# Low-rank norm within the projections; expert sum joined tile by tile with the next norm and with the output store

**Trace summary.** The page is one execution under the profiler, slowest core; times in us unless marked ns, Lnnn a source line. Parts: engine busy times, 40 slices in busy tenths (PEclk is TensorE's granted clock), DMA queues, the critical chain, the costliest instruction groups (busy, mean ns, idle before and its releaser), DMA issues. The chain is left out here.

```text
span 3004.9 us, 37818 instructions
## 1 busy us (share of the span) xinstructions
PE 2647.1 (88%) x15472; PEld 1436.0 (48%) x15472; DVE 786.2 (26%) x1723; ACT 534.9 (18%) x1265; POOL 488.3 (16%) x710
## 2 busy tenths in 40 slices
PE   6997898995968889999699999959999879999994
PEld 3654445442664444466455555524445444444441
DVE  2305111305322132051421111121346341111112
ACT  2105001222221021151100100102244310100000
POOL 1626110016110122072000000010144100000001
PEclk9997898996959999998799999979999789999997
DMA  4211003112000041011589999964010059999996
GB/s 166 79 61 43 28 32 113 39 35 73 2 4 28 8 163 57 29 44 64 219 339 411 411 411 411 411 247 161 3 58 30 29 214 371 411 411 411 411 411 239
DMA packets 180178, 532.34 MB, mean 177 GB/s; under 512 B 21264, under 2 KB 31376, under 8 KB 180048
## 3 DMA queue, kind: packets, MB, share of 16 engines
q1 hardware_dynamic: 167440, 505.22, 43.4%
q10 hardware_dynamic: 10240, 16.79, 1.5%
q0 software_dynamic: 2368, 8.52, 0.8%
HBM read 507.26 MB, written 23.10 MB: 176 GB/s over the span
## 5 line engine op out<-in xcount | busy, mean ns | idle before, releaser
L374 PE MATMUL psum<-weight_ring,hidden_T 128*128 128x512 f32 (+3 forms) x1792 | 714.0, 556 | 15.6 <-DMA arena<-in_p_T 11.9
L374 PEld LDWEIGHTS psum<-weight_ring,hidden_T 128*128 128x128 f32 x1792 | 339.3, 195 | 365.3 <-issue 289.6
L2694 PE MATMUL psum<-hidden_T,arena 128*128 128x128 f32 x2304 | 288.8, 281 | 21.5 <-DVE hidden_T L2689 21.5
L2694 PEld LDWEIGHTS psum<-hidden_T,arena 128*128 128x128 f32 x2304 | 271.9, 195 | 70.8 <-issue 48.7
L2705 PE MATMUL psum<-arena,hidden_T 128*64 128x512 f32 x1344 | 295.7, 592 | 0.0
L2717 PE MATMUL psum<-weight_ring,hidden_T 128*64 128x512 f32 x1024 | 238.1, 607 | 39.6 <-DMA weight_ring<-in_moe_w_down 38.6
L2958 POOL DMA_INDIRECT arena<-expert_rows_out,arena x18 | 20.1, 1119 | 1086.1 <-PEq L2947 1081.2
L2705 PEld LDWEIGHTS psum<-arena,hidden_T 128*64 128x64 f32 x1344 | 100.0, 137 | 188.3 <-issue 188.3
L2705 PE MATMUL psum<-weight_ring,hidden_T 128*64 128x512 f32 x704 | 155.0, 592 | 0.0
L2717 PEld LDWEIGHTS psum<-weight_ring,hidden_T 128*64 128x64 f32 x1024 | 71.6, 139 | 159.5 <-issue 137.6
L374 PE MATMUL psum<-hidden_T,weight_ring 128*128 128x512 f32 (+2 forms) x288 | 123.6, 586 | 3.3 <-PEq L299 3.3
(11 more groups left out here) (501 smaller groups left out, 2851.4 us busy)
## 6 DMA issues: line engine op xcount, KB each, us to landing
arena<-in_moe_w_up SPq DMA_DIRECT2D x84, 2048.0 KB, 24.0
weight_ring<-in_moe_w_down SPq DMA_DIRECT2D x64, 2048.0 KB, 24.1
weight_ring<-in_moe_w_up SPq DMA_DIRECT2D x44, 2048.0 KB, 23.3
expert_rows_out<-arena ACTq DMA_DIRECT2D x128, 128.0 KB, 5.7
weight_ring<-in_hg_w_in SPq DMA_DIRECT2D x8, 2048.0 KB, 8.6
weight_ring<-in_ev_w_in SPq DMA_DIRECT2D x8, 1536.0 KB, 6.9
weight_ring<-in_fox_w_in SPq DMA_DIRECT2D x6, 2048.0 KB, 8.2
weight_ring<-in_od_w_in SPq DMA_DIRECT2D x5, 2048.0 KB, 8.0
```

The lines of the kernel that those rows point to most:

```text
L374: last = nc.tensor.matmul(out, l, r, start=i == 0, stop=i == len(left) - 1)
L2694: last = nc.tensor.matmul(g.psum[:, c // 4, (c % 4) * P:(c % 4 + 1) * P], keep[:, i, c * P:(c + 1) * P], row[:, i, :], start=i == 0, stop= ...
```

**Starting point.**

| | before |
|---|---|
| median of 3 runs | 3002.64 us (3001.19 to 3007.14) |
| profiled execution: time, span | 3006.97 us, 3004.9 us |
| PE busy, granted clock | 2647.1 us (88%), 0.926 |
| DVE / ACT / POOL busy | 786.2 / 534.9 / 488.3 us |
| DMA moved | 532.34 MB, mean 177 GB/s |

**Reference program.**

```python
# latent attention in the odd layer
z = h @ w_in
cq, ckv, k_rope, c_gate, qkv, d_b, d_a, d_gate = _split(z, ODD_WIDTHS)   # 256, 128, 64, 512, 1536, 4, 4, 512
q = (rmsnorm(cq, q_a_norm) @ w_uq).reshape(B, T, H_C, DQK_C)
kv = (rmsnorm(ckv, kv_a_norm) @ w_ukv).reshape(B, T, H_C, D_NOPE + DV_C)
...
qkv = jax.nn.silu(causal_depthwise_conv(qkv, conv_w))
...
# second block, 16 meta tokens ahead of 512 tokens, model width 1024
for i in range(2):
    if i == 0: h = h + fox_attention(rms_norm(h, fox_norm[j]), ...)
    else:      h = h + hgrn2_recurrence(rms_norm(h, hg_norm[j]), ...)
    h = h + hier_moe(rms_norm(h, moe_norm[i]), ...)      # two experts of 32 per token
return h[:, N_META:]
```

**Patch.** Three things. The low-rank norm moves into `stage_odd_in`: its squares run on ScalarE at the first convolved unit, its scalings at the second, and its four transposed tiles are four new units ("turn") behind the third; `stage_mla_low` goes. `stage_mla_up` waits for its head gains ahead of their first use instead of at its start. `stage_combine_norm` (layer 0) adds, squares, roots, scales and transposes tile by tile in one block and fills the weight ring up to the fourth chunk after the sixth gather; `stage_combine_store` (layer 1) stores each tile after its second addition, and `stage_store` goes.

```diff
--- before.py
+++ after.py
@@ -968,7 +968,6 @@
     g.o_low = g.take(4, 448)
     stage_norm(g, XT, g.gain(1), chunks[0] + 4)
     stage_odd_in(g, chunks, up[0] + 2)
-    stage_mla_low(g, up[0] + 4)
     stage_mla_up(g, up, out[0] + 4)
     stage_mla_attention(g, out[0] + 4)
     g.top = keep
@@ -980,6 +979,7 @@
 def stage_odd_in(g, chunks, ring_upto):
 
     nc = g.nc
+    g.m_low = g.take(3, SEQ)
     mark = g.top
     ready, freed_a, freed_v, zeroed, taps_in, convd, silud, chain = g.sig(
         "product_ready", "bank_read_by_scalar", "bank_read_by_vector", "padding_zeroed", "layer_vectors_loaded", "channels_convolved", "channels_activated", "vector_step")
@@ -993,11 +993,16 @@
     tmp = g.take(3, 16)
     logk = g.take(16)
     roots = g.take(32)
+    low_sq, low_scaled = g.sig("rows_squared", "rows_scaled")
+    low_gain, low_ss = g.take(3), g.take(8)
+    junk, low = g.take(4, 384), g.take(4, 384)
+    low_parts = [(t, part) for t in range(4) for part in (slice(0, 256), slice(256, 384))]
     byhead = lambda ap: ap.rearrange("p (h t) -> p t h", h=HD)
     units = [("low", 0, t) for t in XT] + [("small", 1, t) for t in XT]
-    units += [("conv", 2 + f // 4, f) for f in range(12)]
+    units += [("conv", 2, f) for f in range(3)] + [("turn", 2, t) for t in XT]
+    units += [("conv", 2 + f // 4, f) for f in range(3, 12)]
     units += [("cgate", 5, t) for t in XT] + [("dgate", 6, t) for t in XT]
-    width = {"low": 448, "cgate": 512, "conv": 512, "small": 8, "dgate": 512}
+    width = {"low": 448, "cgate": 512, "conv": 512, "turn": 384, "small": 8, "dgate": 512}
     scalar = lambda kind: kind in ("cgate", "dgate", "conv")
     freed, na, nv = [], 0, 0
     for kind, c, x in units:
@@ -1032,6 +1037,11 @@
                     w = g.weights(chunks[c])
                     f = x % 4
                     products(nc, bank, [w[:, k, f * P:(f + 1) * P] for k in range(KD)], [g.hT[:, k, META:] for k in range(KD)]).then_inc(*ready.up())
+                elif kind == "turn":
+                    pe.wait_ge(*low_scaled.at(2 * x))
+                    for k in range(3):
+                        last = nc.tensor.transpose(bank[:, k * P:(k + 1) * P], low[:, x - 1, k * P:(k + 1) * P], g.c("identity"))
+                    last.then_inc(*ready.up())
                 else:
                     rows_by_weights(g, pe, bank, x, chunks[c]).then_inc(*ready.up())
                 if u + 1 == len(units) or units[u + 1][1] != c:
@@ -1049,6 +1059,8 @@
             sp.dma_start(taps, g.a["od_conv_T"].rearrange("(f p) k -> p f k", p=P)).then_inc(*taps_in.up(16))
             sp.dma_start(gate_in[:, 0, :], g.a["od_a_log"].to_broadcast([P, HD])).then_inc(*gates_in.up(16))
             sp.dma_start(gate_in[:, 1, :], g.a["od_dt_bias"].to_broadcast([P, HD])).then_inc(*gates_in.up(16))
+            sp.dma_start(low_gain[:, 0:2], g.a["od_q_a_norm"].rearrange("a (k p) -> p (a k)", p=P), allow_slow_non_contiguous=True).then_inc(*gates_in.up(16))
+            sp.dma_start(low_gain[:, 2:3], g.a["od_kv_a_norm"].rearrange("a (k p) -> p (a k)", p=P), allow_slow_non_contiguous=True).then_inc(*gates_in.up(16))
             g.feed(sp, ring_upto)
 
         @block.scalar
@@ -1072,12 +1084,18 @@
                     if x:
                         activate(x - 1)
                     if x == 0:
+                        for n, (t, part) in enumerate(low_parts):
+                            act.wait_ge(*freed_v.at(t + 1))
+                            nc.scalar.activation(junk[:, t, part], g.o_low[:, t, part], ACT.Square, accum_out=low_ss[:, n:n + 1]).then_inc(*low_sq.up())
                         act.wait_ge(*freed_v.at(8))
                         nc.scalar.activation(g.o_beta, g.o_small[:, :, 0:4], ACT.Sigmoid).then_inc(*betas.up())
                         act.wait_ge(*exp_in.at(1))
                         nc.scalar.activation(tmp[:, 1, :], tmp[:, 1, :], ACT.Exp, scale=-1.0).then_inc(*exps.up())
                         nc.scalar.activation(tmp[:, 2, 0:4], gate_in[:, 0, :], ACT.Exp).then_inc(*exps.up())
                     if x == 1:
+                        act.wait_ge(*rooted.at(2))
+                        for n, (t, part) in enumerate(low_parts):
+                            nc.scalar.activation(low[:, t, part], g.o_low[:, t, part], ACT.Copy, scale=low_ss[:, n:n + 1]).then_inc(*low_scaled.up())
                         act.wait_ge(*exp_in.at(2))
                         nc.scalar.activation(tmp[:, 1, :], tmp[:, 1, :], ACT.Ln).then_inc(*logs.up())
                     if x == 5:
@@ -1089,12 +1107,16 @@
                     dst = g.o_cgate if kind == "cgate" else g.o_dgate
                     nc.scalar.activation(dst[:, x - 1, :], bank, ACT.Silu).then_inc(*freed_a.up())
                     if (kind, x) == ("cgate", 4):
-                        act.wait_ge(*rooted.at(1))
+                        act.wait_ge(*rooted.at(3))
                         nc.scalar.activation(logk, roots[:, 16:32], ACT.Ln).then_inc(*logs.up())
 
         @block.gpsimd
         def _(pool):
-            pool.wait_ge(*freed_v.at(9))
+            pool.wait_ge(*low_sq.at(8))
+            pairs = low_ss.rearrange("p (t n) -> p n t", n=2)
+            for n, size in enumerate((256, 128)):
+                inverse_root(g, pool, pairs[:, n, :], pairs[:, n, :], 1.0 / size, gchain, rooted)
+            pool.wait_ge(*freed_v.at(13))
             inverse_root(g, pool, roots, roots, 1.0, gchain, rooted)
 
         @block.vector
@@ -1104,7 +1126,7 @@
 
             def gates(f):
                 if f == 0:
-                    dve.wait_ge(*gates_in.at(32))
+                    dve.wait_ge(*gates_in.at(64))
                     dve.wait_ge(*freed_v.at(8))
                     v.tensor_tensor(fl(0), g.o_small[:, :, 4:8], gate_in[:, 1, :].unsqueeze(1).to_broadcast([P, 4, HD]), ALU.add).then_inc(*chain.up())
                     dve.wait_ge(*chain.last())
@@ -1148,13 +1170,16 @@
                         v.scalar_tensor_tensor(a, z[:, 1 + k:1 + k + SEQ], taps[:, x, k:k + 1], a, ALU.mult, ALU.add).then_inc(*chain.up())
                         dve.wait_ge(*chain.last())
                     v.scalar_tensor_tensor(a, z[:, 4:4 + SEQ], taps[:, x, 3:4], a, ALU.mult, ALU.add).then_inc(*convd.up())
+                elif kind == "turn":
+                    dve.wait_ge(*ready.at(u + 1))
+                    v.tensor_tensor(g.m_low[:, :, (x - 1) * P:x * P], g.psum[:, u % NB, 0:384].rearrange("p (c n) -> p c n", c=3), low_gain.unsqueeze(2).to_broadcast([P, 3, P]), ALU.mult).then_inc(*freed_v.up())
                 elif not scalar(kind):
                     dve.wait_ge(*ready.at(u + 1))
                     dst = g.o_low[:, x - 1, :] if kind == "low" else g.o_small[:, x - 1, :]
                     v.tensor_copy(dst, g.psum[:, u % NB, 0:width[kind]]).then_inc(*freed_v.up())
             dve.wait_ge(*summed.at(8))
             v.tensor_copy(roots, stats[:, 0:32]).then_inc(*freed_v.up())
-            dve.wait_ge(*rooted.at(1))
+            dve.wait_ge(*rooted.at(3))
             dve.wait_ge(*decayed.at(1))
             dve.wait_ge(*betas.at(1))
             rq, rk = byhead(roots[:, 0:16]), byhead(roots[:, 16:32])
@@ -1167,57 +1192,6 @@
             dve.wait_ge(*logs.at(2))
             v.tensor_tensor(g.o_shift, byhead(logk), g.o_shift, ALU.subtract).then_inc(*chain.up())
             dve.wait_ge(*chain.last())
-    g.top = mark
-
-
-def stage_mla_low(g, ring_upto):
...
@@ -1299,7 +1273,6 @@
         @block.vector
         def _(dve):
             v = nc.vector
-            dve.wait_ge(*gains_in.at(32))
             for i in range(len(units) + 2):
 
                 if i < len(units):
@@ -1323,6 +1296,7 @@
                 if i >= 2:
                     n = i - 2
                     buf = b[:, n % 4, :, :]
+                    dve.wait_ge(*gains_in.at(32))
                     dve.wait_ge(*rooted.at(n + 1))
                     v.tensor_tensor(buf, buf, ss[:, n % 4, :].unsqueeze(2).to_broadcast([P, 2, DQK]), ALU.mult).then_inc(*chain.up())
                     dve.wait_ge(*chain.last())
@@ -2374,7 +2348,10 @@
     stage_route(g, tiles, g.gain(4 + layer), keep, router, weights, gw, dest, slot, over)
     stage_experts(g, layer, tiles, keep, slot, over, weights)
     g.top = 5 * D + 64
-    stage_combine(g, tiles, gw, dest, ring_upto)
+    if layer:
+        stage_combine_store(g, tiles, gw, dest)
+    else:
+        stage_combine_norm(g, tiles, g.gain(3), gw, dest, ring_upto)
     g.top = 0
@@ -2934,36 +2911,139 @@
     g.top = mark
 
 
-def stage_combine(g, tiles, gw, dest, ring_upto):
-
-    nc = g.nc
-    added = g.sig("residual_added")
-    yb = g.take(10, D)
-    jobs = [(t, k) for t in tiles for k in range(2)]
+def gather_result(g, yb, dest, job, sem):
+
+    n, t, k = job
+    r = TILES[t][1]
+    g.nc.gpsimd.indirect_dma_start(out=yb[0:r, n, :], out_offset=None, in_=g.a["y_rows"],
+                                   in_offset=bass.IndirectOffsetOnAxis(ap=dest[0:r, k, t:t + 1], axis=0)).then_inc(sem, 16)
+
+
```

(133 more changed lines are left out.)

**Predicted.** All three places were taken to lie on the whole kernel's path, as every engine meets at a stage's end, with TensorE nearly idle there; savings of 9 + 3 + 3 = 15 us gave 2987.5 us, range 2980 to 2994.

**Effect.** Run time stayed within half a per cent, down by 0.4%.

| | before | after |
|---|---|---|
| median of 5 runs | 3002.99 us (3001.19 to 3008.01) | 2990.2 us (2988.49 to 2997.76) |
| profiled execution: time, span | 3006.97 us, 3004.9 us | 2997.76 us, 2995.9 us |

The ratio is 0.996, with a 95% interval of 0.9943 to 0.9978: 6.6 to 17.1 us of 3002.99. The two profiled spans differ by 9.0 us; the profiled execution of the changed kernel was the slowest of its five.

The account below looks back on a forecast made before the run.

Parts of the forecast that it names:

- the low-rank norm that left its own stage: From the last gate to the up-projection: moving the norm into the projections saves 9 us net.
- the first normed multiplication: In the up-projection: it comes about 13.7 us earlier, with the head gains there at about 673.6 us.
- 3.2 us of transposes: In the projections, which TensorE bounds: the 12 moved transposes give back 3.2 us.
- 1.4 us of waiting for the gates' logarithm: In the projections: scalings of 2.9 us ahead of a logarithm with about 1.9 us to spare, 1.4 us of waiting.
- The sum joined with the norm: Layer 0, from the last addition to the recurrence's matmuls, 13.8 us before: joining by tile saves 3 us.
- The part behind the last addition: Layer 0: square, root, scaling, transposes and move of the last tile remain, about 7.5 us.
- only two moves of 2 us and some contention: Layer 0: two tiles' moves (2 us) delay VectorE's last addition, and the ring's 8 MB compete with the last gathers.
- The store by tile: End of layer 1: storing by tile saves 3.8 us less 0.8 us of delayed gathers, 3 us.
- The tail behind the last addition: End of layer 1: a last tile of 0.5 MB saves three quarters of about 5 us, 3.8 us.
- the delay of the additions by the earlier stores: End of layer 1: the earlier stores delay gathers by 0.8 us.
- The three parts: Low-rank norm 9 us, layer 0's joined sum 3 us, layer 1's store 3 us: 15 us saved in sum.

**Why the prediction was right, and where its terms were not.**

**Outcome.** 2987.5 us was forecast, 15 us less than before, and 2990.2 us was measured, 12.8 us less; the range of 2980 to 2994 holds it.

**The main cause** is the low-rank norm that left its own stage. With it alone moved into the projections, and the up-projection's wait for its head gains made later with it, the kernel took 2994.6 us beside 3007.59 us before (ratio 0.9954, 0.9939 to 0.9969). The old stage and the wait behind it kept TensorE idle or slow: from the last gate's eviction (ScalarE's read of its result) to the first issue of the next layer's weights 37.5 us passed before, 24.4 us after, while the projections became 2.7 us longer where the norm's work now stands. Net 10.4 us in the two profiles, where 9 us were forecast. Other profiles say the same: 37.8 and 38.4 us in two more with the old stage, 23.1 to 24.4 us in three more without it.

**The terms of that sum.** The forecast let the first normed multiplication come 13.7 us earlier; counted from the last gate's eviction it was 14.0 us. For the projections 4.6 us were to be given back: 3.2 us of transposes, their length in the old stage, and 1.4 us of waiting for the gates' logarithm, which ScalarE reaches later behind the scalings. The wait was 1.13 us. The transposes took 1.50 us, and this term was mis-sized: they now follow busy matmuls at a granted clock of 1.00, one of them takes 0.27 us, and none waits. In the old stage they followed an idle 7.4 us and ran at 0.50, one took 0.42 us, and their weight loads waited another 0.7 us for the scalings. In the Trainium skill, "TensorE: Matmul & The Clock Gate", section "HAM oscillation — how this bites in real kernels", waits between bursts of matmuls make the next burst start at half clock; the two granted clocks of these transposes agree.

**The later wait for the head gains** is worth 2.7 us, but only together with the rest: put back into the changed kernel it cost 2.7 us up to the next layer's weight load. Moved alone in the kernel before it gained nothing there, as slow products (7.69 us for 16 matmuls, against 5.40 us in the changed kernel) took its place.

**The sum joined with the norm was forecast at 3 us and gave 0.3 us in the two profiles.** From the first gather to the recurrence's first matmul 33.4 us passed before and 33.1 us after. The same stretch varies: to the recurrence's start it took 33.3, 33.5 and 34.0 us in three profiles without the join, and 33.0, 31.4 and 30.0 us in three with it, 2.1 us less in the mean. The part behind the last addition was forecast at 7.5 us and measured at 7.6. The failed step is that only two moves of 2 us and some contention would delay the last addition. It ended 25.5 us after the first gather instead of 19.6. VectorE's queue has the moves of earlier tiles (its reads of their transposes) ahead of the last additions, and they waited 1.61 and 2.55 us for TensorE's transposes, a wait that the forecast put at nothing. In the other two profiles with this join that wait was 2.5 and 1.4 us, and the last addition ended after 24.1 and 22.4 us. With the ring's loads held back, and with all gathers issued ahead of the roots, a wait of 2.5 to 3 us stayed, and the stage started after 31.0 us in either case, within the spread of the unaltered join. No run puts the moves behind the additions, so how much of the lost time is the waits' and how much the gathers' stays open.

**The store by tile was forecast at 3 us and gave 1.7 us.** The tail behind the last addition went from 7.25 to 2.98 us, 4.3 us where 3.8 were forecast. The mis-sized term is the delay of the additions by the earlier stores, put at 0.8 us and measured at 2.6 us. Other profiles agree: the additions ended 17.5 to 18.0 us after the first gather in three without the early stores, 19.9 to 20.8 us in four with them, and the span ended after 24.7 to 25.3 and 22.9 to 23.9 us. With all stores held until the last addition the additions ended after 17.3 us, and the span 24.3 us after the first gather. In the Trainium skill, "DMA: Bandwidth & Descriptors", section "Queues, rings and completion order", each DMA engine takes turns between the queues with work. That stores on one queue delay gathers on another agrees with it, though no run here shows the turns themselves.

**Not in the forecast:** in the two profiles the lead fell from 11.1 to 4.4 us within the latent attention, whose code is unchanged, because TensorE was granted 0.50 of its clock for longer. That stage took 74.2 us there, and 67.6 to 72.7 us in four other runs with the norm moved; 67.5, 68.0 and 68.3 us in three with the norm in its old place. With the norm moved the two longest, 74.2 and 72.7 us, had a granted clock of 0.50 and 0.62 from 748 to 766 us, the other three 0.94 to 1.00. Whether the new place makes the low clock more likely stays open: five profiles against three don't settle it.

**Some of the agreement is luck.** The three parts sum to 12.4 us in the two profiles, where 15 were forecast. The attention stage took 6.7 us back, and stages whose code is unchanged were 3.3 us shorter in sum, which leaves 9.0 us. The medians differ by 12.8 us. The low-rank part alone was 13.8 us faster by its ratio and both joins alone 4.5 us, which the whole change does not reach; the intervals allow it.

**What to carry to other kernels.**

Small chains in a stage of their own cost here their whole length in TensorE's time; under another stage's matmuls they cost what their TensorE part takes at full clock and what they delay in the queues they join. When work is joined by tile, read each engine's queue in order: a move that waits for another engine holds the additions behind it. A wait is worth its length only if nothing slower stands right behind it.

**What was not expected of the hardware.**

- TensorE busy for 18.00 of 18 us (748 to 766) stayed at a granted clock of 0.50, the level of 1.2 GHz, in one run, and had 1.00, the level of 2.4 GHz, in another run with the same code there. From 730 to 744 us it had 0.50 in both, and from 740 to 744 us it was busy for 4.00 and 3.97 of 4 us. The stage differed by 5 us (74.2 and 69.0).
- The 12 transposes took 3.23 us at a granted clock of 0.50 after 7.44 us without a matmul, and 1.50 us at 1.00 in the middle of the projections.
- Stores issued from 2980.92 us on delayed indirect gathers of another queue: behind the first gather a wait of 3.09 us, against 0.70 us at most in the kernel before and 0.87 us with the same stores held back.
